# Roots on GpSimd in three loops of one, eight and two columns

**Profiler page.** One profiled execution on the slowest core, in us unless ns is written; L12 is line 12 of the kernel. 1 busy time (PEld: TensorE's weight loads), 2 busy tenths in 40 slices (PEclk: granted clock), 3 DMA queues, 4 the chain that ended last, 5 costly groups with the idle time before them and its releaser, 6 DMA issues.

```text
span 3110.1 us, 30366 instructions
## 1 busy us (share of the span) xinstructions
PE 2769.9 (89%) x13010; PEld 1659.7 (53%) x13010; DVE 672.5 (22%) x1630; ACT 384.2 (12%) x736; POOL 97.0 (3%) x48
## 2 busy tenths in 40 slices
PE   9999999999999999999999999766676999776675
PEld 4567755677557774677658766222222656322221
DVE  2610013000140012600255503110011242110011
ACT  1300002000130001300021112000000222100000
POOL 1000000000000000000000000000000000000000
PEclk9999999999999999999998899887778999887788
DMA  8244443544434434344423064999999625899998
GB/s 306 95 162 154 158 131 125 174 150 134 162 101 168 151 127 164 106 163 148 142 90 139 22 217 174 374 422 421 421 421 407 220 88 221 355 421 422 421 421 346
DMA packets 248842, 703.23 MB, mean 226 GB/s; under 512 B 18827, under 2 KB 119689, under 8 KB 200323
## 3 DMA queue, kind: packets, MB, share of 16 engines
q1 hardware_dynamic: 247408, 699.43, 60.1%
q10 hardware_dynamic: 1299, 1.83, 0.2%
HBM read 698.33 MB, written 1.05 MB: 225 GB/s over the span
## 4 chain that ended last, share of the span: by engine, by line
PE 56%; DMA 20%; issue 16%; SPq 3%; DVE 3%; ACT 1%; POOL 1%; DVEq 0%; POOLq 0%; ACTq 0%
PE lin L733 30%; PE sco L733 24%; DMA ring<-in_moe_w_down 5%; DMA arena<-in_moe_w_gate 4%; DMA ring<-in_moe_w_up 4%; SPq L570 3%; DMA ring<-in_moe_w_gate 2%; PE trp L855 1%; DMA x<-in_moe_w_down 1%; DMA x<-in_moe_w_up 1%; DMA arena<-in_moe_w_up 1%; DMA x<-in_moe_w_gate 1%; DVE arena L2420 1%; POOL roots L2236 1%; DMA ring<-in_ln_b 0%
## 5 line engine op out<-in xcount | busy, mean ns | idle before, releaser
L733 PE MATMUL lin<-ring,arena 128*128 128x512 f32 (+4 forms) x3212 | 1190.4, 581 | 18.7 <-DMA ring<-in_moe_w_down 10.9
L733 PEld LDWEIGHTS lin<-ring,arena 128*128 128x128 f32 (+1 forms) x3212 | 517.0, 176 | 572.3 <-issue 554.1
L733 PE MATMUL sco<-arena,ring 128*128 128x256 f32 (+2 forms) x2900 | 616.9, 374 | 0.5 <-DVE arena L2821 0.3
L733 PEld LDWEIGHTS sco<-arena,ring 128*128 128x128 f32 x2900 | 539.9, 190 | 88.6 <-issue 17.7
L733 PE MATMUL sco<-ring,arena 128*32 128x512 f32 (+2 forms) x1396 | 330.5, 804 | 175.7 <-DMA arena<-in_moe_w_gate 48.5
L733 PE MATMUL sco<-arena 128*32 128x512 f32 (+6 forms) x1344 | 316.2, 599 | 88.0 <-DMA ring<-in_moe_w_up 40.1
L733 PE MATMUL lin<-arena 128*32 128x512 f32 (+8 forms) x1736 | 294.5, 413 | 24.9 <-DMA ring<-in_moe_w_down 13.2
L733 PEld LDWEIGHTS sco<-ring,arena 128*32 128x32 f32 (+1 forms) x1396 | 88.6, 150 | 345.7 <-issue 343.5
L733 PEld LDWEIGHTS sco<-arena 128*32 128x32 f32 (+4 forms) x1344 | 118.2, 168 | 195.7 <-issue 186.8
L733 PEld LDWEIGHTS lin<-arena 128*128 128x128 f32 (+4 forms) x1736 | 159.4, 172 | 108.8 <-issue 88.9
L2493 DVE TENSOR_TENSOR arena<-arena,sco 128x256 f32<-128x256 f32 x88 | 37.1, 421 | 815.7 <-ACT arena L1910 815.7
(11 more groups left out here) (268 smaller groups left out, 1175.7 us busy)
## 6 DMA issues: line engine op xcount, KB each, us to landing
ring<-in_w_gate_up SPq DMA_DIRECT2D x88, 1024.0 KB, 5.1
ring<-in_moe_w_up SPq DMA_DIRECT2D x84, 1024.0 KB, 27.0
ring<-in_moe_w_gate SPq DMA_DIRECT2D x80, 1024.0 KB, 27.0
ring<-in_moe_w_down SPq DMA_DIRECT2D x76, 1024.0 KB, 27.0
arena<-in_moe_w_gate SPq DMA_DIRECT2D x46, 1024.0 KB, 26.6
ring<-in_w_down SPq DMA_DIRECT2D x44, 1024.0 KB, 4.8
arena<-in_moe_w_down SPq DMA_DIRECT2D x41, 1024.0 KB, 27.0
arena<-in_moe_w_up SPq DMA_DIRECT2D x40, 1024.0 KB, 27.3
```

Of the source, the lines that this page charges most:

```text
L733: return nc.tensor.matmul(o, lhsT, rhs, start=start, stop=stop)
```

**Old kernel.**

- median of three runs: 3097.76 us
- profiled execution, its own time: 3111.87 us
- its span: 3110.1 us
- PE busy: 2769.9 us (89%)
- DVE busy: 672.5 us (22%)
- POOL busy: 97.0 us (3%), of which roots (L2236) 96.6 us, 42 of 2303 ns in the mean
- mean granted TensorE clock: 0.936

**Task.**

```python
def _standardize(x, eps):
    mu = jnp.mean(xf, -1, keepdims=True)
    var = jnp.mean(jnp.square(xf - mu), -1, keepdims=True)
    return ((xf - mu) * lax.rsqrt(var + eps)).astype(x.dtype)
...
for layer in range(DEPTH_2):
    mix = mixer_ab(h, ...) if layer % 2 == 0 else mla(h, ...)
    h = layer_norm_2(DN_ALPHA * h + mix, ln1_g[layer], ln1_b[layer])
    xa = mem_cross_attention(h, mem, ...)
    h = layer_norm_2(DN_ALPHA * h + xa, ln2_g[layer], ln2_b[layer])
    ff = hier_moe(h, ...)
    h = layer_norm_2(DN_ALPHA * h + ff, ln3_g[layer], ln3_b[layer])
```

**Patch.** The one loop of GpSimd over all roots becomes three loops one behind the other, and each takes only the first `n` columns of its buffers: 1 for the 22 roots of the first block, 8 for the 6 of the recurrent mixer, 2 for the 14 that follow. Who asks, who waits and the semaphores are the same.

```diff
+ROOTS_FIRST = NT * (1 + 2 * FIRST_LAYERS + len(range(0, FIRST_LAYERS, 3)))
+ROOTS_MIXER = NT * 3
...
-            with rounds(pool, ROOTS // 2, {asked: 2}):
-                for b in range(2):
-                    pool.wait_ge(root_asked, asked.next())
-                    nc.gpsimd.tensor_tensor(root_out[:, b, :], root_in[:, b, :], root_power, ALU.pow).then_inc(root_done, 1)
+            for count, n in ((ROOTS_FIRST // 2, 1), (ROOTS_MIXER // 2, 8), ((ROOTS - ROOTS_FIRST - ROOTS_MIXER) // 2, 2)):
+                with rounds(pool, count, {asked: 2}):
+                    for b in range(2):
+                        pool.wait_ge(root_asked, asked.next())
+                        nc.gpsimd.tensor_tensor(root_out[:, b, 0:n], root_in[:, b, 0:n], root_power[:, 0:n], ALU.pow).then_inc(root_done, 1)
```

**Outcome.** Change in run time: -0.2%.

| | before | after |
|---|---|---|
| median of 20 runs | 3105.44 us (3096.36 to 3116.38) | 3099.61 us (3093.92 to 3104.09) |
| span of the profiled execution | 3110.1 us | 3094.7 us |
| mean granted TensorE clock of it | 0.936 | 0.942 |
| POOL busy | 97.0 us | 60.0 us |

The ratio of the two is 0.998, with a 95% interval of 0.9971 to 0.9989: 5.8 us less.

The account below looks back on a forecast made before the run. It took TensorE's matmuls, and behind the routers the experts' weight loads, to bound the kernel. Waits of 1.5 us plus about 1 us in the mixers, less what loads take back, gave 2 us: 3,096 us, range 3,086 to 3,107.

Parts of the forecast that it names:

- the 2 us of the sum: Whole kernel: 1.5 us of TensorE's waits plus about 1 us in the mixers, less what the loads take back.
- 15 to 35 us of VectorE come free: 26 layer normalisations: shorter roots free perhaps 15 to 35 us of VectorE's 42 us of idle time.
- The first block doesn't notice: Through the first 1,950 us: TensorE is busy nine tenths or more, with matmuls queued under each normalisation.
- TensorE waits for the scaled x only ahead of the routers: Ahead of the routers: TensorE waited for the scaled x twice, 1.5 us in all, counted as gain.
- small waits in the mixers: In the mixers: small waits that go, worth about 1 us.
- The loads take some of it back: Behind the routers: experts wait for weights, 80.0 us on one load kind; an earlier router finds the same transfers.
- The end of the kernel gains nothing: Last two output scalings: they follow VectorE's own operations with no idle time ahead, so shorter roots give nothing.
- the slower of the two times that the kernel shows: Experts' transfers: new timing or loop starts shift them 13 us higher, 3,111 us; slower by over 0.5%: 0.04.

Follow-up runs that it names:

- a later comparison: The unchanged change timed again beside the kernel before, together with three variants of its root widths: 3103.23 us beside 3103.49 us, ratio 1.0008 (0.9993 to 1.0023).

**Why the prediction was right, and what it had wrong.**

The forecast was 3096 us, no difference beyond half a per cent, within 3086 to 3107. Measured were 3099.61 us beside 3105.44 us, a ratio of 0.998 (0.9971 to 0.9989), and in a later comparison 3103.23 us beside 3103.49 us. **The time hardly moved because TensorE, which sets it, waited for a normalisation's root in only two places, ahead of the two routers, 1.5 us in all**; narrower roots free VectorE and GpSimd, and elsewhere TensorE has other matmuls to do meanwhile. At equal granted clock, kernels with the last 14 roots narrow are 2.1 us faster (standard error 0.7), and one with only the first 22 roots narrow is 0.2 us faster (standard error 1.0), which is nothing.

The main mechanism was right; that the time came within 4 us of the forecast is in part luck. The forecast took 2 us from 3097.76 us, the median of three runs of the kernel before, and the median of 20 runs was 3105.44 us. The same 2 us taken from that would have been 3103.4 us. The measured difference of 5.8 us is more than the 2 us of the sum, and the second time it was 0.3 us.

- *A root of 1.64 us can shrink, the 1 us under VectorE's centring cannot; 15 to 35 us of VectorE come free.* Right. A root alone went from 1.64 to 0.55 us, beside the centring from 2.60 to 1.52 us, and VectorE's waits in the 26 layer normalisations from 42.1 to 15.0 us, 27 us less. The Trainium skill, page "SBUF — State Buffer", section "SBUF: two separate sides", states that GpSimd shares one pair of ports with VectorE, and that a VectorE operation with two SBUF inputs that starts first keeps a GpSimd operation that reads SBUF waiting until it is done. The trace agrees: the centring starts first and reads x and the ring, and every root beside it is 0.97 us longer than one alone, whatever its width (1.52 against 0.55, 2.60 against 1.64, 5.13 against 4.16).
- *The first block doesn't notice, since matmuls are queued under each normalisation.* Right: the recurrence, the stage behind the first block, asked for its keys' roots at 1612.79 us before and 1612.91 us after. VectorE's new free time became a wait for TensorE (0.79 us at the addition behind the scaling). The slack is small, though: roots of 24 columns made this block 24 us longer.
- *TensorE waits for the scaled x only ahead of the routers, 1.5 us in all, and gains that.* Right, and the cleanest result: 0.6 and 0.9 us in each of three traces with the last 14 roots eight wide, nothing in each of three with them two wide.
- *About 1 us more comes from small waits in the mixers.* Not seen. The recurrent mixer's roots kept their eight columns; from the roots after the first experts through latent and cross attention it took 227.59 us before and 227.80 us after, and TensorE's waits for VectorE in that stage were the same.
- *The loads take some of it back, as a router that is a microsecond earlier finds the same transfers.* Wrong. Later routers delayed the experts by all of their wait and more: with 24 columns in the last 14 roots the waits ahead of the routers were 3.11 and 3.46 us, where the change has none, and the two stages from there through the experts were 7.1 and 5.6 us longer than in the change. Behind the first of these waits the granted clock was 0.50 for 8 us, behind the second 0.57 and 0.58. The short waits can cost clock too, a term that the sum lacked: the kernel before, after 0.94 us of waiting ahead of its second router, ran six matmuls in 4.08 us that take 2.82 us in the change. In three of six places with a short wait the matmuls behind it were slowed so, in none of six places without one.
- *The end of the kernel gains nothing.* Right: from the first root of the last normalisation to the end it took 9.34 us before and 9.33 us after.
- *What could make it slower is the slower of the two times that the kernel shows, 13 us higher.* The 13 us are real, but these are not two levels: 20 runs of the kernel before spread from 3096 to 3116 us. And the experts' transfers are not what varies most; the clock granted to TensorE in the recurrence is. That stage took from 159.8 to 172.8 us in six traces with the same code in it, the same matmuls ran at a mean clock of 0.84 or 0.93, and two traces of the same changed kernel differ by 6 us there. Over 83 runs the time falls by 2.3 us for each 0.001 of mean clock. The Trainium skill, page "TensorE: Matmul & The Clock Gate", section "What's actually happening", says of a kernel's start that the number of matmuls at the low clock differs from run to run of the same kernel. The two traces of the changed kernel show such a difference in the middle of the kernel: in the same 8 us one does 68 matmuls at a granted clock of 1.00 and the other 38 at 0.50.

So of the 15.4 us between the two profiled executions 12.7 us are the recurrence's clock and about 3 us the routers' stages. Of the 5.8 us between the medians about 2 us are the roots, if the gain at equal clock holds there too. What the other 4 us are was not shown: the granted clocks of the kernel before are not known for those runs, apart from the profiled one. In the later comparison the changed kernel had a mean clock of 0.9401 and the one before 0.9415, and the gain was not to be seen. There the three kernels with any narrow roots had a mean clock of 0.9398 in 36 runs and the two with eight columns everywhere 0.9415 in 47 runs; at 2.3 us for each 0.001 that costs 3.9 us, more than the roots give. With the first 22 roots alone narrow the mean clock was lowest (0.9392) and the time 1.0018 of before (1.0003 to 1.0033). Whether a kernel's timing makes the clock fall more or less often stays open, and with it whether the change as a whole makes the kernel faster.

**What to carry to other kernels.**

Work taken from an engine off the critical path is worth only the waits that the bounding engine has for it; look for those waits by name, in each stage, before you count the time saved (here 27 us of VectorE, 1.5 us of TensorE). Slack is lopsided: making such a root 1 us shorter than it was gave nothing in the first block, and making it 2.5 us longer than it was (24 columns instead of eight) made that block 24 us longer. When two profiles of nearly the same kernel differ by more than the waits that went, cut them into stages by instructions that both have and compare the granted clock before believing the sum. A gain of 2 us in a kernel whose runs spread over 20 us needs its own stage as evidence; the medians of two comparisons gave 5.8 and 0.3 us.

**What the runs showed of the hardware.**

- A power on GpSimd over 128 partitions takes 0.55 us for one column, 0.70 for two, 1.64 for eight and 4.16 for 24: about 0.4 us and 0.16 us for each column. Columns that nobody reads cost as much as others.
- A wait of 3.1 us of TensorE in the middle of dense work was followed by some 8 us at a granted clock of 0.50. The stages with waits of 3.1 and 3.5 us were 7.1 and 5.6 us longer, so a wait cost about twice its length. Behind waits of 0.6 and 0.9 us the clock fell in three places and held in three.
- In the recurrence, where TensorE was busy 6.5 to 6.7 us of each 8, the clock fell in some executions and held in others with the same busy time.
